# A transformer trunk on one core: loads, splits and places of the first stage, buffers of the last

## What was changed

In the first stage the value weights are sent ahead of most x tiles: pieces 1 to 5 behind x tile 1, then x tile 2, pieces 6 and 7, and x tiles 3 to 7. Pieces 3 to 7 get places of their own (RX, five pieces), so their loads don't wait for a split; each waits instead for the landing of the load three before it, since the three semaphores raw_full are shared. GpSimd subtracts the low halves of the even pieces, VectorE those of the odd ones (`value_lo`, a new semaphore v_lo). A root of a single column (WARM) comes first on ScalarE, so that the table with the root is loaded before the first Square. ScalarE's and VectorE's orders are written out for tiles 0 and 1; ScalarE's copy of the product of tile t (`evac_values`) moves behind by one tile. TensorE's transposes of tile t+1 move into tile t, behind three of its eight pieces, except those of tile 1. Two gain semaphores become one ("ends").

In the last stage FO has a buffer for each of the eight tiles. ScalarE no longer waits for outputs; it squares each half of a tile when that half is added, scales the first sum (Identity) and takes the root of the second sum with the first as its bias. The last tile is scaled and sent in two halves.

```diff
+        RX = at("RX", 128, [5, PK, PW])
...
-        FO = at("FO", 180, [2, D])
+        FO = at("FO", 108, [NT, D])
...
+        FS2, WARM = SM[:, 414:422], SM[:, 422:423]
...
+        def raw_at(p):
+
+            return RX[:, p - NRAW] if NRAW <= p < N_VAL else RAW[:, p % NRAW]
...
-                if p >= NRAW:
+                if NRAW <= p < N_VAL:
+                    sp.wait_ge(raw_full[p % NRAW], 16 * (p // NRAW))
+                elif p >= N_VAL:
                     sp.wait_ge(w_hi, p - NRAW + 1)
                     sp.wait_ge(w_lo, p - NRAW + 1)
...
             load(0)
             load_x(1)
-            for p in (1, 2):
+            for p in range(1, 6):
                 load(p)
             load_x(2)
-            load_x(3)
-            for p in range(NRAW, N_VAL):
-                load(p)
-                if p - NRAW < 4:
-                    load_x(p - NRAW + 4)
+            load(6)
+            load(7)
+            for tt in range(3, NT):
+                load_x(tt)
...
-            for tt in range(NT):
+            for tt in range(NT - 1):
                 sp.wait_ge(l_o, tt + 1)
-                sp.dma_start(out[0, tt * P:(tt + 1) * P, :], FO[:, tt % 2]).then_inc(out_done[tt % 2], 16)
-            for s in out_done:
-                sp.wait_ge(s, 8 * NT)
+                sp.dma_start(out[0, tt * P:(tt + 1) * P, :], FO[:, tt]).then_inc(out_done[0], 16)
+            for h in range(2):
+                sp.wait_ge(l_o, NT + h)
+                sp.dma_start(out[0, T - P:T, 512 * h:512 * h + 512], FO[:, NT - 1, 512 * h:512 * h + 512]).then_inc(out_done[1], 16)
...
-                pool.tensor_tensor(w_low, RAW[:, p % NRAW], w_high.bitcast(F32), ALU.subtract).then_inc(w_lo, 1)
+                pool.tensor_tensor(w_low, raw_at(p), w_high.bitcast(F32), ALU.subtract).then_inc(w_lo, 2 if p < N_VAL else 1)
 
-            for p in range(N_VAL):
+            for p in range(0, N_VAL, 2):
                 lo(p)
...
+            act.wait_ge(dve_chain, 1)
+            act.activation(WARM, WARM, ACT.Sqrt)
+            first_hi = lambda tt: norm_hi(n1, tt, lambda tt, b: HH[:, 4 * b:4 * b + 4, tt * P:(tt + 1) * P], bank=lambda tt: 2 * (tt % 2))
             x_stat(0)
             hi(1)
             x_stat(1)
             hi(2)
-            for tt in range(NT):
-                norm_hi(n1, tt, lambda tt, b: HH[:, 4 * b:4 * b + 4, tt * P:(tt + 1) * P], bank=lambda tt: 2 * (tt % 2))
+            first_hi(0)
+            hi(4)
+            first_hi(1)
+            hi(6)
+            x_stat(2)
+            hi(N_VAL)
+            x_stat(3)
+            for tt in range(2, NT):
+                evac_values(tt - 2)
+                first_hi(tt)
                 if tt + 2 < NT:
                     x_stat(tt + 2)
-                hi(min(5 + 3 * tt, N_VAL))
-                if tt:
-                    evac_values(tt - 1)
+            evac_values(NT - 2)
...
-                if tt >= 2:
-                    act.wait_ge(l_o, tt - 1)
-                    act.wait_ge(out_done[tt % 2], 16 * (tt // 2))
-                link(act.activation(FO[:, tt % 2], X[:, tt], ACT.Square, accum_out=FS[:, tt:tt + 1]))
-                act.activation(FS[:, tt:tt + 1], FS[:, tt:tt + 1], ACT.Sqrt, bias=RMS_EPS, scale=1.0 / D).then_inc(l_std, 1)
+                for h, sums in enumerate((FS, FS2)):
+                    c = slice(512 * h, 512 * h + 512)
+                    act.wait_ge(f_add, 16 * (FF_ITERS - 1) + 2 * tt + h + 1)
+                    link(act.activation(FO[:, tt, c], X[:, tt, c], ACT.Square, accum_out=sums[:, tt:tt + 1]))
+                    if h == 0:
+                        link(act.activation(FS[:, tt:tt + 1], FS[:, tt:tt + 1], ACT.Identity, bias=RMS_EPS, scale=1.0 / D))
+                act.activation(FS[:, tt:tt + 1], FS2[:, tt:tt + 1], ACT.Sqrt, bias=FS[:, tt:tt + 1], scale=1.0 / D).then_inc(l_std, 1)
...
+            def value_lo(p):
+                dve.wait_ge(w_hi, p + 1)
+                w_high, w_low = split_at(p)
+                TT(w_low, raw_at(p), w_high.bitcast(F32), ALU.subtract).then_inc(v_lo, 1)
...
+            link(dve.memset(WARM, 1.0))
+            dve.wait_ge(gain_in["ends"], 16)
+            first_scale(0)
+            value_lo(1)
+            first_scale(1)
+            first_lo(0)
+            value_lo(3)
+            first_lo(1)
+            value_lo(5)
+            first_scale(2)
+            value_lo(7)
+            for tt in range(2, NT):
+                if tt + 1 < NT:
+                    first_scale(tt + 1)
+                first_lo(tt)
...
-                STT(FO[:, tt % 2], X[:, tt], FR[:, tt:tt + 1], GBL[:, :], ALU.mult, ALU.mult).then_inc(l_o, 1)
+                for c in ((slice(0, D),) if tt < NT - 1 else (slice(0, 512), slice(512, D))):
+                    STT(FO[:, tt, c], X[:, tt, c], FR[:, tt:tt + 1], GBL[:, c], ALU.mult, ALU.mult).then_inc(l_o, 1)
...
-                pe.wait_ge(w_lo, p + 1)
+                if p < N_VAL and p % 2:
+                    pe.wait_ge(v_lo, p // 2 + 1)
+                else:
+                    pe.wait_ge(w_lo, p + 1)
...
             for tt in range(NT):
-                if tt + 1 < NT:
-                    x_tile1(tt + 1)
+                if tt == 0:
+                    x_tile1(1)
                 pe.wait_ge(n1.lo, 2 * tt + 2)
                 if tt >= 4:
                     pe.wait_ge(job_evac, tt - 3)
                 for k in range(N_VAL):
+                    if k == 3 and 0 < tt < NT - 1:
+                        x_tile1(tt + 1)
```

More of the change, by code:

```diff
@@ L321, in build @@
         set_in = {"G": loaded[0:2], "U": loaded[2:4]}
-        gain_in = {k: sem(f"gain_{k}") for k in ("mix", "mem_cross", "ffn", "final")}
+        gain_in = {k: sem(f"gain_{k}") for k in ("ends", "mem_cross", "ffn")}
+        v_lo = sem("v_lo")
         job_evac, v_mm = sem("job_evac"), sem("v_mm")
@@ L463, in load @@
                 if width == 512:
-                    dst, src = RAW[:, p % NRAW].rearrange("p k c -> p (k c)"), w[r0:r0 + P, c0:c0 + 512]
+                    dst, src = raw_at(p).rearrange("p k c -> p (k c)"), w[r0:r0 + P, c0:c0 + 512]
                 else:
@@ L473, in _ @@
             load_x(0)
-            sp.dma_start(GB[:, :], io["norm_mix"][0:1, :].broadcast_to([P, D])).then_inc(gain_in["mix"], 16)
+            sp.dma_start(GB[:, :], io["norm_mix"][0:1, :].broadcast_to([P, D])).then_inc(gain_in["ends"], 16)
             sp.dma_start(ID, io["consts"][:, C_ID:C_ID + P]).then_inc(ident_in, 16)
@@ L557, in _ @@
             sp.wait_ge(w_used, used_by("U", FF_ITERS - 1, "A22"))
-            sp.dma_start(GBL[:, :], io["norm_final"].rearrange("(a d) -> a d", a=1).broadcast_to([P, D])).then_inc(gain_in["final"], 16)
-            for tt in range(NT):
+            sp.dma_start(GBL[:, :], io["norm_final"].rearrange("(a d) -> a d", a=1).broadcast_to([P, D])).then_inc(gain_in["ends"], 16)
+            for tt in range(NT - 1):
                 sp.wait_ge(l_o, tt + 1)
-                sp.dma_start(out[0, tt * P:(tt + 1) * P, :], FO[:, tt % 2]).then_inc(out_done[tt % 2], 16)
-            for s in out_done:
-                sp.wait_ge(s, 8 * NT)
+                sp.dma_start(out[0, tt * P:(tt + 1) * P, :], FO[:, tt]).then_inc(out_done[0], 16)
+            for h in range(2):
+                sp.wait_ge(l_o, NT + h)
+                sp.dma_start(out[0, T - P:T, 512 * h:512 * h + 512], FO[:, NT - 1, 512 * h:512 * h + 512]).then_inc(out_done[1], 16)
+            sp.wait_ge(out_done[0], 16 * (NT - 1))
+            sp.wait_ge(out_done[1], 32)
         @block.gpsimd
@@ L848, in hi @@
                         act.wait_ge(w_lo, p - NW + 1)
-                    act.activation(split_at(p)[0], RAW[:, p % NRAW], ACT.Copy).then_inc(w_hi, 1)
+                    act.activation(split_at(p)[0], raw_at(p), ACT.Copy).then_inc(w_hi, 1)
             def stat(nn, tt, src, junk, S, wait_src):
@@ L1358, in _ @@
             for tt in range(NT):
-                act.wait_ge(f_add, 16 * (FF_ITERS - 1) + 2 * tt + 2)
-                if tt >= 2:
-                    act.wait_ge(l_o, tt - 1)
-                    act.wait_ge(out_done[tt % 2], 16 * (tt // 2))
-                link(act.activation(FO[:, tt % 2], X[:, tt], ACT.Square, accum_out=FS[:, tt:tt + 1]))
-                act.activation(FS[:, tt:tt + 1], FS[:, tt:tt + 1], ACT.Sqrt, bias=RMS_EPS, scale=1.0 / D).then_inc(l_std, 1)
+                for h, sums in enumerate((FS, FS2)):
[5 more added lines that the diff above has]
+                act.activation(FS[:, tt:tt + 1], FS2[:, tt:tt + 1], ACT.Sqrt, bias=FS[:, tt:tt + 1], scale=1.0 / D).then_inc(l_std, 1)
         @block.vector
@@ L1391, in norm @@
             def norm(nn, src, dst, S, R, gb, gain, hdst, ldst, bank=lambda tt: 2 * (tt % 4)):
-                dve.wait_ge(gain_in[gain], 16 if gain == "mix" else 32)
+                dve.wait_ge(gain_in[gain], 32)
                 scale(nn, 0, src, dst, S, R, gb)
@@ L1397, in norm @@
                     norm_lo(nn, tt, hdst, ldst, bank)
```

(14 more changed lines are left out.)

## What the kernel has to compute

```
h = rmsnorm(x, norm_mix)
aq, ak, av, bq, bk, bv, cin = split(h @ w_in)      # w_in: 1024 x 3072
x = x + concat(window_gqa(...), diff_attention(..., bv, ...), rwkv7_bidir(cin, ...)) @ w_out
x = x + cross_attn(rmsnorm(x, norm_cross), rmsnorm(mem, norm_mem), ...)
gate, up = split(rmsnorm(x, norm_ffn) @ ffn_w_gu)
x = x + (silu(gate) * up) @ ffn_w_down
return rmsnorm(x, norm_final)
```

## Where the time went without the edit

| | us |
|---|---|
| runs (three) | 1697.89, 1699.0, 1699.16; median 1699.0 |
| profiled execution, its own time | 1700.19 |
| its span, first to last instruction | 1697.4 |
| mean granted TensorE clock, share of full speed | 0.987 |

### Profiler output for the unedited kernel

How to read it: one execution, slowest core, us unless ns; L and a number is a source line. 1 busy time by engine, 2 the same in 40 slices (tenths; PEclk the granted TensorE clock), 3 DMA queues, 4 the chain that set the end, 5 groups by cost and what they waited for, 6 DMA issues and landing times.

```text
span 1697.4 us, 32025 instructions
## 1 busy us (share of the span) xinstructions
PE 1623.1 (96%) x13273; PEld 1340.7 (79%) x13273; DVE 809.4 (48%) x1284; ACT 736.9 (43%) x1363; POOL 764.1 (45%) x674
## 2 busy tenths in 40 slices
PE   6999999999977999989999999999999999999997
PEld 5888878778865687868888888788888888888886
DVE  3203888427265775643531567543443343344336
ACT  4323888643256544442554664233224223322323
POOL 5222666121144833354546105665547556555650
PEclk9999999999979999989999999999999999999999
DMA  6110000221000010016334003021112012111203
GB/s 206 44 50 30 1 1 1 69 69 38 25 1 6 4 46 12 4 45 237 98 93 129 27 1 92 27 74 63 38 50 75 29 46 75 63 38 50 75 1 124
DMA packets 62398, 91.63 MB, mean 54 GB/s; under 512 B 4418, under 2 KB 45536, under 8 KB 62000
## 3 DMA queue, kind: packets, MB, share of 16 engines
q1 hardware_dynamic: 61312, 87.08, 15.7%
q0 software_dynamic: 944, 2.52, 0.6%
HBM read 83.29 MB, written 6.29 MB: 53 GB/s over the span
## 4 chain that ended last, share of the span: by engine, by line
PE 86%; DVE 6%; ACT 3%; DMA 2%; issue 1%; POOL 1%; SPq 0%; ACTq 0%; DVEq 0%
PE PS L2263 8%; PE PS L2630 7%; PE PS L2631 7%; PE PS L2632 7%; PE PS L1982 5%; PE PS L1985 5%; PE PS L1983 5%; PE PS L2637 4%; PE PS L2638 4%; PE PS L2639 4%; PE PS L1995 4%; PE PS L1997 4%; PE PS L1996 4%; PE PS L2087 3%; PE PS L2131 3%; PE PS L2335 2%
## 5 line engine op out<-in xcount | busy, mean ns | idle before, releaser
L580 POOL TENSOR_TENSOR WL<-RAW,WH 128x512 fp32r<-128x512 f32 x124 | 175.8, 1429 | 370.2 <-ACT WH L849 369.9
L1930 DVE TENSOR_TENSOR X<-PS,X 128x512 f32<-128x512 f32 x160 | 110.6, 692 | 109.1 <-PE PS L2639 109.1
L756 POOL TENSOR_TENSOR WL<-WU_RAW,WH 128x512 fp32r<-128x512 f32 x60 | 77.3, 1296 | 187.9 <-ACT WH L833 187.9
L1982 PE MATMUL PS<-HH,WH 128*128 128x512 f32 x400 | 158.5, 396 | 0.3 <-DVE SM L1404 0.3
L1983 PE MATMUL PS<-HL,WH 128*128 128x512 f32 x400 | 155.8, 389 | 0.0
L849 ACT ACTIVATE WH<-RAW 128x512 fp32r<-128x512 f32 x124 | 76.1, 630 | 163.3 <-PE PS L1985 38.5
L2637 PE MATMUL PS<-WH,FH 128*128 128x512 f32 x352 | 137.0, 389 | 1.7 <-DVE FL L1884 1.7
L2638 PE MATMUL PS<-WL,FH 128*128 128x512 f32 x352 | 136.9, 389 | 0.0
L2639 PE MATMUL PS<-WH,FL 128*128 128x512 f32 x352 | 136.9, 389 | 0.0
L1985 PE MATMUL PS<-HH,WL 128*128 128x512 f32 x400 | 128.5, 389 | 0.0
L2632 PE MATMUL PS<-HH,WL 128*128 128x512 f32 x320 | 124.5, 389 | 0.0
(11 more groups left out here) (393 smaller groups left out, 3956.3 us busy)
## 6 DMA issues: line engine op xcount, KB each, us to landing
RAW<-in_w_in SPq DMA_DIRECT2D x48, 256.0 KB, 2.9
WD_RAW<-in_ffn_w_down SPq DMA_DIRECT2D x44, 256.0 KB, 2.7
WG_RAW<-in_ffn_w_gu SPq DMA_DIRECT2D x20, 512.0 KB, 4.2
WU_RAW<-in_ffn_w_gu SPq DMA_DIRECT2D x20, 512.0 KB, 4.5
RAW<-in_w_out SPq DMA_DIRECT2D x32, 256.0 KB, 2.8
XT<-in_x SPq DMA_DIRECT2D x8, 512.0 KB, 5.1
X<-in_x SPq DMA_DIRECT2D x8, 512.0 KB, 5.8
RAW<-in_x_wq SPq DMA_DIRECT2D x16, 256.0 KB, 2.7
```

The source lines that it names most:

```text
L580: pool.tensor_tensor(w_low, RAW[:, p % NRAW], w_high.bitcast(F32), ALU.subtract).then_inc(w_lo, 1)
L756: pool.tensor_tensor(w_low, quarter(kind, i, name), w_high.bitcast(F32), ALU.subtract).then_inc(w_lo, 1)
L1982: pe.matmul(where(ct, i), wh[:, k, c], ah(kt)[:, t0:t0 + n], start=first and starts(ct, i), stop=False, skip_group_check=True)
```

## Measured

The kernel now needs 0.51% less time.

| | before | after |
|---|---|---|
| median of five runs each (us) | 1699.0 (1696.38 to 1701.62) | 1691.07 (1687.41 to 1693.12) |
| ratio after/before, 95% interval | | 0.9949 (0.9937 to 0.9961) |
| profiled execution, its own time | 1700.19 | 1691.07 |
| its span | 1697.4 | 1689.3 |
| mean granted TensorE clock | 0.987 | 0.988 |

A forecast was written before the change was run, and what follows sets the result against it. TensorE, busy 96% of the span, was taken as the bound, leaving only start and tail to shorten. First stage 6.9 plus tail 2.35 made 9.2 us, from the 1699.0 median to 1689.8, range 1687.5 to 1693.5.

The forecast's parts named there:

- Loads: First stage: x tile 2 lands about 14.3 us, pieces 6 and 7 by about 15.4; upper bound near 23.
- Root table: ScalarE's start: loading the table before the first Square is worth nothing, at most 1.28 us.
- Order on VectorE: First stage: piece 1's low half delays x tile 1's scaling; first matmul at 14.8 us, 1.2 later than before.
- Split by two engines: Low halves on GpSimd and VectorE: the second comer waits, the last ends at 21.4 us; without waiting, 20.3.
- Rival C: First stage and tail: engines don't hinder one another, last transfer lands 0.5 us sooner; total 10.8, 1688.2 us; chance 0.10.
- TensorE in tile 0: Value product: turn from half to full clock at 17.9 us, tile 0 ends at 22.1; first stage gives 6.9.
- Rival A: Tile 0: late clock or late pieces, ending near 25 us; total gain 6.3, 1692.7 us; chance 0.18.
- Rival D: First stage: low halves complete no sooner than 26.06 us, only the last stage pays; 1696.6 us; chance 0.04.
- Transposes inside a tile: Value product: tile t+1's transposes move into tile t, with 1.6 us slack; cost nothing.
- GpSimd's queue: First stage: GpSimd's small loads start about 21 us instead of 26, wanted only at 72.61; worth nothing.
- rival B: Tiles 2 to 7: chain over 4.2 us stalls TensorE; 1696.7 to 1703.4 us; no change 0.03, slower 0.03.
- Tail: Last stage: eight FO buffers end ScalarE's output waits, last scaling ends at 1691.95 instead of 1694.30; gain 2.35 us.

The follow-up runs named there:

- e4: Changed kernel without the early root, so the root's table loads after the first Square again; vectors' transpose at 65.49 us, span 1683.5 us.
- e6: Changed kernel with all eight low halves on GpSimd and none on VectorE; vectors' transpose at 65.79 us, span 1686.0 us.
- e9: Changed kernel with VectorE scaling x tile 1 before piece 1's low half and ScalarE copying pieces 4 to 7 before x tile 2's statistics; 1691.26 us.
- e12: The changed kernel once more, unchanged; 1690.06 us, ratio 0.9945 to before.
- e7: Changed kernel with the new load order but without the five own places, three RAW places again; vectors' transpose at 67.69 us, span 1692.7 us.
- e8: Changed kernel with its new places but the load order of before; vectors' transpose at 67.24 us, span 1688.2 us.
- e5: Changed kernel with the transposes of tile t+1 back ahead of tile t's matmuls; vectors' transpose at 65.78 us, span 1686.8 us.
- e3: Before with eight FO buffers and nothing else; 6.72 us from last matmul's end to span's end, span 1695.6 us.
- e10: Changed kernel with both the load order and the three RAW places of before; vectors' transpose at 70.05 us, span 1694.5 us.
- e11: Before with only the new load order and RX places, all engine orders as before; vectors' transpose at 72.60 us, span 1693.8 us.

## Looking back

### Why the prediction was right

**Loads.** The pieces were to be there before ScalarE asks for them, and were. The last landings inside were forecast too early: x tile 2 was put at 14.3 and landed at 15.8, pieces 6 and 7 were to be there by about 15.4. They were sent at 10.9 and 12.0 as the gating by earlier landings allowed, but took 5.7 and 5.1 us, which puts them at 16.6 and 17.1. DMA issues of after, 10.8 to 12.4 us:

```profile
XT<-in_x SPq DMA_DIRECT2D x1, 512.0 KB, 5.4
RX<-in_w_in SPq DMA_DIRECT2D x2, 256.0 KB, 5.4
```

I had taken the queue to be short once x tiles 3 to 7 stood behind; the windows show the transfers at a share of 0.80 in 10 to 15 us and of 0.99 in 15 to 20. It cost nothing because ScalarE reached pieces 6 and 7 at 17.63 (forecast 18.1). The margin was 0.5 us, not the 2.7 of the forecast.

**Root table.** Costed at nothing, and e4 measures nothing once its start, 0.25 sooner, is taken off. In after the scaling of x tile 0 begins at 6.52, in e4 at 7.21; the work behind waits for x tile 1 in both.

**Order on VectorE.** First matmul forecast at 14.8, measured 14.44: low half of piece 1 at 10.67, scaling at 11.47 (forecast 11.75), transposes at 12.81 (13.2). The mechanism is shown by e6 and e9, which start at 13.32 and 13.61 when that low half is not ahead.

**Split by two engines.** I let the second comer wait for the first. VectorE's 1.43 and 1.79 end 0.55 behind GpSimd, as in the earlier trace rows; GpSimd's piece 6, sent into the scaling of x tile 2, took 2.08 instead of 1.29. Piece 7 was forecast for 21.4, it came at 21.02. The Trainium skill's rule ("GPSIMD Engine Reference", section 1, Specifications), that GpSimd shares its SBUF interfaces with VectorE, agrees with these rows. Rival C, by which the engines don't hinder one another, is out. What the prediction left unasked is the stage without the split: e6 has the same mark, so the split and what it costs at the start cancel.

**TensorE in tile 0.** The prediction reads the half pitch at the start as half clock; the granted clock in these rows is 1.00, in before too, so its sign of 1.00 from 18 us on told nothing, and only that for 25 to 30 us did. The turn was forecast at 17.9, the pitch changes at 18.42; end of tile 0 forecast at 22.1, measured 22.08; clock in 25 to 30 us forecast 1.00, measured 1.00. The first stage was to give 6.9 and gave 6.89. That it agrees to 0.01 has some luck in it: the turn came 0.5 later and the first matmul 0.4 earlier than forecast. Nor could the turn be forecast to 1 us from one profile, as e12 shows; the pieces at 21.0 hold the end in any case. Rival A (25.0) is out, but e7 (24.05) and e8 (23.58) show how near it is: either half of the loads left out gives most of it. Rival D (low halves no sooner than 26.06) is out with the last one at 21.02.

**Transposes inside a tile, GpSimd's queue.** The period of a tile is 6.36 (24.14 to 30.50), without a stall: rival B is out (its slow end is 1703.6 by its own terms, 1689.8 + 6 x 2.3, not 1703.4). e5, with the old position, has the same mark. The slack of 1.6 measures 1.75 (low half ready at 26.70, wanted at 28.45), and the part brings nothing here.

**Tail.** Forecast 2.35 with nothing for the smaller transfer; measured 2.61. The last scaling was to end 3.8 after the last matmul and ends 3.88 after it (before 6.16). What lies behind it shrank from 3.10 to 2.77: the 0.3 of the last transfer (2.3 for 2.6), inside the 0 to 0.7 that stood in the text. VectorE is next in line, with 2.59 a tile, as the prediction said. The prediction put the last root 2.26 after the last matmul's end and it comes 2.24 after it. What it did not see is that a whole Square has the root there as soon (2.14 in e3) and that VectorE is free at the same moment, so that the halves carry none of the gain.

**The sum.** 9.50 by the marks against 9.2. By the ratios the gain is 8.7 (6.6 to 10.7) and 9.3 (7.1 to 11.4): the difference of forecast and median, 1.3 us, is less than these intervals.

What I had not seen is how the parts lean on each other. The prediction gave the first stage to the loads and charged the orders with a cost. e10 and e11 show that the loads alone are worth nothing and the rest of the change alone (orders, split, early table) 2.6 of the 6.9. The sum came out right since it was made from one timeline of all engines together, not from a price for each edit.

### What to carry to other kernels

When loads are put in a new order, put the engine that consumes them in the same order: one instruction that waits for a load now sent late (here a Square of x tile 2) holds everything landed behind it, and gave the whole gain away in e11. Build the forecast of a start-up stage as one timeline of all engines, and check where two limits end together, since speeding up one of them then brings nothing. Where a buffer count is what makes the engine wait, raise the count first and look who is late next before splitting instructions.

### What the runs showed of the hardware

- TensorE's rise from half to full pitch came at 15.8 us in one profile of the changed kernel (e12) and at 18.4 in another (after), with the first matmul at 14.45 and 14.44 and the same work ahead of it. The granted clock reads 1.00 throughout in both. What fixed the moment within these 2.7 us stays open, and so does whether the half pitch before it is the clock.
- Over the same instructions the time at half clock in two stretches of the middle went from 20.2 to 41.0 us between profiles, and the middle with it by 6.4 us (e4 and e12). That is more than most parts of this change are worth; a mark inside the trace resolves 0.3 us where the total does not.
- The hindrance between VectorE and GpSimd goes both ways and hits more than products of two tiles: the scaling of an x tile took 1.61 and 2.36 instead of 1.28 beside GpSimd's low halves (e6), GpSimd's low half 2.08 instead of 1.29 beside that scaling (after).
- The time from issue to landing of a 256 KB load was 2.6 at the least in before and 5.7 and 5.1 us for pieces 6 and 7 of after, which were on their way while the transfers' share was 0.80 (255 GB/s in 10 to 15 us) and 0.99 (373 GB/s in 15 to 20): a load sent early into a busy queue is not an early load.
